# Token rows of expert pairs loaded by an indirect transfer instead of gathered by one-hot products

## The diff under test

For pairs 1 to 7 the token rows come from memory. The scaled rows `htok` (256 x 2048) are stored once to a scratch tensor. TensorE multiplies `hot` with a column of token numbers, which gives the token number of each slot; VectorE writes them out as integers. GpSimd then starts, for each pair, an indirect transfer of 128 rows of 8 KB into one half of `htok`, two pairs ahead. The gather becomes transposes of these rows instead of products with the one-hot matrix. Pair 0 is gathered as before. Where a combine and a gather could meet, the gather's rounds come last, ahead of the down product. The rare branch loads `htok` back first.

```diff
@@ -1965,6 +1965,8 @@
     comb = b.sb(f"comb{l}", [P, 3, T], inner)
     act_g = b.sb(f"act_g{l}", [P, 2, FF], inner)
     uT = b.sb(f"uT{l}", [P, 2, 4, CAP], inner)
+    token = b.sb(f"token_no{l}", [P, 2], inner)
+    rows_at = inner.enter_context(nc.sbuf_tensor(f"rows_at{l}", [P, E // 2], mybir.dt.int32))
     f = b.mixT[:, 0:HP, :].rearrange("p k t -> p (k t)")
     p_x = b.ps(f"p_x{l}", [P, 2, NB], inner)
     p_gu = b.ps(f"p_gu{l}", [P, 2, NB], inner)
@@ -1981,6 +1983,9 @@
     silu, u_ready, t_ready, t_evac = S("silu"), S("u_ready"), S("ut_ready"), S("ut_evac")
     d_act, d_dve = S("down_evac_act"), S("down_evac_dve")
     own_dve, act_clear = S("own_dve"), S("act_clear")
+    token_ready, rows_counted, rows_ready, tokens_stored = (
+        S("token_ready"), S("rows_counted"), S("rows_ready"), S("tokens_stored"))
+    rows_in = [S(f"rows_in{i}") for i in range(2)]
     PAIRS = E // 2
     ROUNDS = 5
     base_use = ring.uses
@@ -2019,33 +2024,50 @@
             pe.wait_ge(hot_first, 1)
             pe.wait_ge(act_clear, 1)
 
-            def gather(pair):
-
-                if pair:
-                    pe.wait_ge(hot_ready, 1)
-                wait(pe, c_evac, 8 * combined[0])
-                wait(pe, g_act, 3 * pair)
-                wait(pe, g_dve, 2 * pair)
-                for r in range(ROUNDS):
-                    if r in (2, 4):
-                        pe.wait_ge(g_act, 3 * pair + r // 2)
-                    if r == 3:
-                        pe.wait_ge(g_dve, 2 * pair + 1)
-                    if r < 4:
+            def gather_round(pair, r):
+
+
+                if r == 0:
+                    wait(pe, c_evac, 8 * combined[0])
+                    wait(pe, g_act, 3 * pair)
+                    wait(pe, g_dve, 2 * pair)
+                    if pair:
+                        pe.wait_ge(rows_in[pair % 2], 16 * ((pair + 1) // 2))
+                if r in (2, 4):
+                    pe.wait_ge(g_act, 3 * pair + r // 2)
+                if r == 3:
+                    pe.wait_ge(g_dve, 2 * pair + 1)
+                if r < 4:
+                    if pair == 0:
                         pe.wait_ge(token_scaled, 2 * (r // 2) + 2)
-                        for j in range(4):
-                            k = 4 * r + j
-                            for tt in range(2):
-                                mm = pe.matmul(p_x[:, r % 2, j * 2 * CAP:(j + 1) * 2 * CAP],
-                                               htok[:, tt, k * P:(k + 1) * P], hot[:, tt, 2 * pair:2 * pair + 2, :],
-                                               start=tt == 0, stop=tt == 1)
-                    else:
-                        pe.wait_ge(hotq_ready, pair + 1)
+                    for j in range(4):
+                        k = 4 * r + j
+                        out = p_x[:, r % 2, j * 2 * CAP:(j + 1) * 2 * CAP]
+                        if pair:
+                            mm = pe.transpose(out, htok[:, pair % 2, k * P:(k + 1) * P], b.ident[:])
+                            continue
                         for tt in range(2):
-                            mm = pe.matmul(p_x[:, 0, tt * P:(tt + 1) * P], hotq[:, tt], b.ident[:],
-                                           start=True, stop=True)
-                    mm.then_inc(g_ready, 1)
-                gathered[0] = pair + 1
+                            mm = pe.matmul(out, htok[:, tt, k * P:(k + 1) * P], hot[:, tt, 0:2, :],
+                                           start=tt == 0, stop=tt == 1)
+                else:
+                    pe.wait_ge(hotq_ready, pair + 1)
+                    for tt in range(2):
+                        mm = pe.transpose(p_x[:, 0, tt * P:(tt + 1) * P], hotq[:, tt].rearrange("p e n -> p (e n)"),
+                                          b.ident[:])
+                mm.then_inc(g_ready, 1)
+                if r == ROUNDS - 1:
+                    gathered[0] = pair + 1
+
+            def row_numbers():
+
+
+                pe.wait_ge(hot_ready, 1)
+                pe.wait_ge(token_ready, 1)
+                for pair in range(1, PAIRS):
+                    for tt in range(2):
+                        mm = pe.matmul(p_t[:, 1, pair:pair + 1], hot[:, tt, 2 * pair:2 * pair + 2, :],
+                                       token[:, tt:tt + 1], start=tt == 0, stop=tt == 1)
+                mm.then_inc(rows_counted, 1)
 
             def gate_up(j):
 
@@ -2068,6 +2090,8 @@
 
             def turn(j):
                 pe.wait_ge(u_ready, j + 1)
+                if j == 0:
+                    pe.wait_ge(rows_ready, 1)
                 wait(pe, t_evac, j)
                 for q in range(4):
                     mm = pe.transpose(p_t[:, q, :], act_g[:, j % 2, q * P:(q + 1) * P], b.ident[:])
@@ -2104,16 +2128,21 @@
 
 
             gathered, combined = [0], [0]
-            gather(0)
+            for r in range(ROUNDS):
+                gather_round(0, r)
+            row_numbers()
             for j in range(E):
                 if j:
                     turn(j - 1)
                 gate_up(j)
+                rounds = []
                 for kind, n in between(j):
-                    if kind == "gather":
-                        gather(n)
+                    if kind == "combine":
+                        combine(n)
                     else:
-                        combine(n)
+                        rounds = [(n, r) for r in range(ROUNDS)]
+                for n, r in rounds:
+                    gather_round(n, r)
                 if j:
                     down(j - 1)
             turn(E - 1)
@@ -2172,15 +2201,32 @@
             pool.memset(act_g[0:C], 0.0).then_inc(act_clear, 1)
             pool.wait_ge(hot_first, 1)
 
-            for pair in range(PAIRS):
-                if pair == 1:
-                    pool.wait_ge(hot_ready, 1)
+            def weighted(pair):
                 wait(pool, g_ready, ROUNDS * pair)
                 for tt in range(2):
                     g = gates[:, tt, 2 * pair:2 * pair + 2].rearrange("p (e o) -> p e o", o=1)
                     ins = pool.tensor_tensor(hotq[:, tt], hot[:, tt, 2 * pair:2 * pair + 2, :],
                                              g.broadcast_to([P, 2, CAP]), ALU.mult)
                 ins.then_inc(hotq_ready, 1)
+
+            def rows_load(pair):
+                pool.wait_ge(g_ready, ROUNDS * max(pair - 2, 0) + 4)
+                pool.indirect_dma_start(htok[:, pair % 2, :], None, d["htok"],
+                                        bass.IndirectOffsetOnAxis(ap=rows_at[:, pair:pair + 1], axis=0)
+                                        ).then_inc(rows_in[pair % 2], 16)
+
+            weighted(0)
+            pool.wait_ge(token_scaled, 4)
+            pool.dma_start(d["htok"].rearrange("(a p) n -> p a n", p=P), htok[:]).then_inc(tokens_stored, 16)
+            pool.wait_ge(hot_ready, 1)
+            pool.wait_ge(tokens_stored, 16)
+            pool.wait_ge(rows_ready, 1)
+            rows_load(1)
+            rows_load(2)
+            for pair in range(1, PAIRS):
+                weighted(pair)
+                if pair + 2 < PAIRS:
+                    rows_load(pair + 2)
 
         @block.vector
         def _(dve):
@@ -2244,6 +2290,9 @@
             one_hot(0, 2).then_inc(hot_first, 1)
             one_hot(2, E).then_inc(hot_ready, 1)
 
+            link(dve.tensor_reduce(token[:, 0:1], b.before[:], AX.X, ALU.add))
+            link(dve.tensor_scalar(token[:, 0:1], token[:, 0:1], -1.0, float(P - 1), ALU.mult, ALU.add))
+            dve.tensor_scalar(token[:, 1:2], token[:, 0:1], float(P), None, ALU.add).then_inc(token_ready, 1)
             link(dve.tensor_scalar(over[:], placed[:], float(CAP), None, ALU.is_ge))
             dve.tensor_reduce(over_n[:], flat(over[:]), AX.X, ALU.add).then_inc(over_summed, 1)
 
@@ -2273,6 +2322,8 @@
                                 ).then_inc(d_dve, 1)
 
             evacuate_gathered(0)
+            dve.wait_ge(rows_counted, 1)
+            dve.tensor_copy(rows_at[:, 1:PAIRS], p_t[:, 1, 1:PAIRS]).then_inc(rows_ready, 1)
             for j in range(E):
                 dve.wait_ge(silu, j + 1)
                 dve.tensor_tensor(act_g[C:P, j % 2, :], act_g[C:P, j % 2, :], p_gu[C:P, j % 2, :], ALU.mult
@@ -2325,6 +2376,7 @@
     silu, u_ready, t_ready, t_evac = S("silu"), S("u_ready"), S("ut_ready"), S("ut_evac")
     d_act, d_dve = S("down_evac_act"), S("down_evac_dve")
     c_ready, c_evac, own_dve, act_clear = S("comb_ready"), S("comb_evac"), S("own_dve"), S("act_clear")
+    tokens_in = S("tokens_in")
 
     def if_over(eng):
         n = eng.value_load(r.over_i[0:1, 0:1], min_val=0, max_val=2 * T)
@@ -2334,6 +2386,7 @@
         @block.sync
         def _(sp):
             with if_over(sp):
+                sp.dma_start(htok[:], d["htok"].rearrange("(a p) n -> p a n", p=P)).then_inc(tokens_in, 16)
                 with sp.Fori(0, PASSES) as p:
                     with sp.Fori(0, E) as e:
                         for q in range(12):
@@ -2348,6 +2401,7 @@
```

(2 more changed lines are left out.)

## The computation

```python
D_MODEL, SEQ, DEPTH, N_EXPERTS, TOP_K, D_EXPERT = 2048, 256, 2, 16, 2, 512

def moe_ffn(h, router_w, router_b, w_gate, w_up, w_down):
    gates = route_grouped_top2(h, router_w, router_b).astype(h.dtype)   # (256, 16), two non-zero a row
    out = jnp.zeros_like(h)
    for e in range(N_EXPERTS):
        u = jax.nn.silu(h @ w_gate[e]) * (h @ w_up[e])
        out = out + gates[:, e:e + 1] * (u @ w_down[e])
    return out

# in each of the two layers, after a mixer:
tokens = (rms_norm(x, norm_ffn[l]) * (1 + sc2) + sh2).reshape(-1, D_MODEL)
f = moe_ffn(tokens, router_w, router_b, exp_w_gate[l], exp_w_up[l], exp_w_down[l])
x = x + gt2 * f[:n_lat].reshape(x.shape)
```

## Baseline

| what | value |
|---|---|
| time, median of 3 runs | 2385.75 us (2384.49 to 2390.53) |
| the profiled execution | 2389.98 us, span 2388.4 us |
| TensorE busy | 2186.8 us (92%) |
| VectorE / ScalarE / GpSimd busy | 879.1 / 446.9 / 206.6 us |
| transfers | 771.29 MB, mean 323 GB/s |
| ring loads of expert weights | 384 of 1024 KB, median 18.4 us from issue to landing |
| gather matmuls | 1024, 123.9 us busy |
| mean granted TensorE clock | 0.96 of full |

### Profiler output for the unedited kernel

The page is one execution under the profiler, slowest core; times in us unless marked ns, Lnnn a source line. Parts: engine busy times, 40 slices in busy tenths (PEclk is TensorE's granted clock), DMA queues, the critical chain, the costliest instruction groups (busy, mean ns, idle before and its releaser), DMA issues. The chain is left out here.

```text
span 2388.4 us, 31783 instructions
## 1 busy us (share of the span) xinstructions
PE 2186.8 (92%) x12668; PEld 1183.0 (50%) x12668; DVE 879.1 (37%) x1859; ACT 446.9 (19%) x891; POOL 206.6 (9%) x401
## 2 busy tenths in 40 slices
PE   7998999999989887888989999999699899999996
PEld 2443344344334445667864444443488754444433
DVE  2045444687757963452121222221321212222222
ACT  2133222222211124430021111110110211111100
POOL 0003222223200001220000000000000000000000
PEclk8898999999979899988999999999899899999999
DMA  9957999998978964819449999999813399999995
GB/s 404 368 220 279 355 351 366 390 349 338 350 275 326 412 253 150 285 39 370 141 162 402 421 421 421 421 421 422 354 55 140 114 405 421 421 421 421 421 421 210
DMA packets 126768, 771.29 MB, mean 323 GB/s; under 512 B 34096, under 2 KB 36096, under 8 KB 39728
## 3 DMA queue, kind: packets, MB, share of 16 engines
q1 hardware_dynamic: 118384, 734.62, 76.4%
q0 software_dynamic: 7184, 34.14, 4.0%
q10 hardware_dynamic: 1072, 0.74, 0.1%
HBM read 727.03 MB, written 42.40 MB: 322 GB/s over the span
## 5 line engine op out<-in xcount | busy, mean ns | idle before, releaser
L2063 PE MATMUL p_gu<-ring,hg 128*64 128x512 f32 x2048 | 447.4, 594 | 4.2 <-DMA ring<-in_experts 4.2
L556 PE MATMUL p_in<-arena 128*128 128x512 f32 (+1 forms) x736 | 291.4, 541 | 6.5 <-DVE rkv L860 6.5
L2063 PEld LDWEIGHTS p_gu<-ring,hg 128*64 128x64 f32 x2048 | 144.7, 137 | 284.0 <-issue 283.8
L2084 PE MATMUL p_d<-ring,uT 128*64 128x512 f32 x1024 | 226.6, 595 | 1.9 <-ACT uT L2148 1.9
L556 PEld LDWEIGHTS p_in<-arena 128*128 128x128 f32 x736 | 134.7, 191 | 170.4 <-issue 165.2
L2278 DVE TENSOR_TENSOR act_g<-act_g,p_gu 64x512 f32<-64x512 f32 x32 | 22.1, 692 | 449.6 <-ACT act_g L2161 449.6
L492 PE MATMUL p_mod<-arena,scol 128*32 128x512 f32 x1088 | 143.3, 610 | 6.7 <-DMA arena<-in_mod_w 6.7
L2084 PEld LDWEIGHTS p_d<-ring,uT 128*64 128x64 f32 x1024 | 71.9, 137 | 137.8 <-issue 134.0
L2100 PE MATMUL p_x<-comb,mixT 128*128 128x256 f32 x512 | 127.6, 392 | 12.2 <-DVE x L2264 5.9
L2039 PEld LDWEIGHTS p_x<-mixT,htok 128*128 128x128 f32 x1024 | 120.8, 197 | 13.7 <-issue 11.4
L2039 PE MATMUL p_x<-mixT,htok 128*128 128x128 f32 x1024 | 123.9, 283 | 2.1 <-DVE mixT L2242 2.1
(11 more groups left out here) (380 smaller groups left out, 2265.8 us busy)
## 6 DMA issues: line engine op xcount, KB each, us to landing
ring<-in_experts SPq DMA_DIRECT2D x384, 1024.0 KB, 18.4
arena<-in_mod_w SPq DMA_DIRECT2D x176, 1024.0 KB, 8.7
arena<-in_w_in SPq DMA_DIRECT2D x35, 1024.0 KB, 7.9
ring<-in_w_out SPq DMA_DIRECT2D x16, 1024.0 KB, 26.1
ring<-in_f_out SPq DMA_DIRECT2D x16, 1024.0 KB, 26.8
scratch_rec<-rec POOLq DMA_DIRECT2D x7, 2180.0 KB, 13.5
arena<-scratch_rec SPq DMA_DIRECT2D x4, 3592.0 KB, 13.3
rec_rc<-scratch_rec SPq DMA_DIRECT2D x4, 3592.0 KB, 16.8
```

The lines of the kernel that those rows point to most:

```text
L556: mm = pe.matmul(p_in[:, bank, 0:cols.stop - cols.start], wring[:, slot, k * P:(k + 1) * P], hT[:, k, cols], start=k == 0, stop=k == KT - 1)
L2063: mm = pe.matmul(p_gu[side * C:side * C + C, j % 2, :], hg[:, (j // 2) % 2, k, (j % 2) * CAP:(j % 2 + 1) * CAP], w[side][:, kk * NB:(kk + ...
L2084: mm = pe.matmul(p_d[rows, cb % 2, :], uT[:, j % 2, q, :], w[:, cb * NB:(cb + 1) * NB], start=q == 0, stop=q == 3)
```

## Forecast, written ahead of the run

Transfers and TensorE both bound the expert layers, transfers slightly later. Row loads 17.4 us, plus row numbers 2, less idle transfers 1.5, give 18 us a layer, 36 for both: 2385.75 + 36 = 2422 us, range 2403 to 2443.

## Measured

The edit cost 1.4% of the run time.

The changed kernel takes 2414.04 us (2410.76 to 2423.57, 4 runs), the kernel before, run beside it, 2385.12 us (2382.53 to 2390.53, 4 runs). The medians differ by 28.9 us. The ratio is 1.0139 with a 95% interval of 1.0115 to 1.0163, so the change costs between 27 and 39 us, clear of the noise. The profiled execution took 2415.41 us, its span is 2413.4 us.

What follows compares the result with a forecast made beforehand.

Steps and rivals of the forecast that it cites:

- The main cause: Expert layers: 1.05 MB of row loads for each of seven pairs add 17.4 us of transfers a layer.
- That 421 GB/s is a limit, not TensorE's demand: Expert layers: full transfers come slightly last, 59.8 us a pair at 421 GB/s against 59.5 us of TensorE.
- The gather's saving: Each of 14 gathers: a 5.2 us chain takes 2.7 us off TensorE, 38 us in all, becoming ring waits.
- The store and the row numbers: Layer start: 2.1 MB store mostly before the first slots are freed; row numbers delay the stream about 2 us.
- idle transfers that the new bytes fill: Early in each layer's stream: idle transfers filled early give back about 1.5 us.
- The other side: Expert layers: row loads fit beside ring loads, 38 us off less 4 us, time 2352 us; faster 0.06.

## Afterwards

### Why the prediction was right, and which term was mis-sized

The forecast was 2422 us in a range of 2403 to 2443; 2414.0 us was measured, slower as forecast.

**The main cause** is the 14.7 MB of token rows on transfers that had no room for them. In the expert stages the transfers were already full: share 1.01 at 421 GB/s, and the 25.2 MB of weights for a pair of experts take 59.8 us at that rate, against 59.5 us of TensorE. The 59.5 us are the time from one gather of the kernel before to the next, which starts at 1350.19 us:

```profile
1290.73 7.49 PE L2039 MATMUL p_x<-mixT,htok 128*128 128x128 f32 x64
```

The change puts 1.05 MB of token rows on the transfers for each of seven pairs in a layer. With the 14 row loads left out of the changed kernel it took 2384.3 us, a ratio of 0.9992 to the kernel before, and the stretch from the first to the last gate product of a layer was 15.4 and 16.2 us shorter than in the changed kernel. With plain loads of the same number and size added to the kernel before, which keeps its slow gathers, it took 2405.1 us, ratio 1.0100 [1.0068, 1.0131]. So the bytes alone cost most of it (20.2 us of 28.9), and the indirect form isn't needed for that.

**That 421 GB/s is a limit, not TensorE's demand.** The step held. With 18.9 MB more to move, the rate stayed at 421 GB/s, and TensorE's waits for the ring rose from 4.2 to 53.7 us. With the ring loads of the kernel before cut to 13/16 of their columns the rate fell to 350 GB/s and the waits vanished. The Trainium skill, DMA: Bandwidth & Descriptors, section Where 436 GB/s comes from, puts the ceiling of the ports of on-chip memory at 435 GB/s. The 421 GB/s here agree with it within 4%. The same section says that for transfers from HBM the HBM side binds, at about 358 GB/s a core; here such loads held 421 GB/s for 400 us at a stretch, and the measurement decides.

**The gather's saving.** The forecast took a chain of transposes and evacuations of 5.2 us where 7.9 us stood, 0.4 us more than the rows it named add up to (3 x 0.6 + 2 x 1.5 = 4.8 us); 4.94 us was measured, so 3.0 us come off TensorE each time. It said that this turns into waits for the ring, and it does: with the row loads left out, and so with nothing but the shorter gather and its preparation, TensorE still waited 21.7 us for the ring and the time stayed that of the kernel before.

**The store and the row numbers.** The 2.1 MB store was to fall ahead of the first freed slots, and it does. It was issued at 1220.1 us and takes 7.1 us to land, 3 us before the first gate product starts at 1230.2 us. The kernel without the row loads still had the store and took no longer than the kernel before. The row numbers take 28 short matmuls, 3.18 us, and the first gate product comes 2.8 and 2.2 us later after the token counts, where 2 us was forecast.

```profile
1220.13 0.79 POOL L2220 DMA_DIRECT2D scratch_htok<-htok  x1
```

```profile
1227.09 3.18 PE L2068 MATMUL p_t<-token_no,mixT 128*128 128x1 f32 x28
1230.20 6.23 PE L2085 MATMUL p_gu<-ring,hg 128*64 128x512 f32 x28
```

**The mis-sized term: idle transfers that the new bytes fill.** The forecast gave back 1.5 us a layer for them, with no row behind that size; about 4 us was right. It had looked at one window of 27 us. There is a hole further on. In the kernel before, TensorE frees no slot while the long gather after the first gate product runs (1247.1 to 1255.0 us), and the transfers dip:

```profile
1248.00:1254.00 6.00, 6.00 (x55) 6.00 (x54) 1.96 (x5) 2.63 (x8) 0.00 (x0) 1.00 1.01 425
1254.00:1260.00 6.00, 6.00 (x36) 2.98 (x36) 1.37 (x4) 1.15 (x4) 0.76 (x2) 1.00 0.76 315
1260.00:1270.00 10.00, 10.00 (x50) 3.31 (x46) 0.00 (x0) 0.46 (x1) 0.00 (x0) 1.00 0.96 365
```

After the change the same stretch is full:

```profile
1240.00:1260.00 20.00, 17.77 (x84) 6.99 (x82) 3.42 (x9) 4.37 (x11) 1.74 (x3) 0.91 1.01 424
1260.00:1280.00 20.00, 20.00 (x96) 6.71 (x94) 1.92 (x2) 1.87 (x3) 0.00 (x0) 1.00 1.01 422
```

From these rows, (421 - 315) / 421 x 6 + (421 - 365) / 421 x 10 = 2.8 us lie in the hole; another 1.4 us lies in the first 8 us after the first gate product starts, where the first row loads run beside the first ring loads and 0.6 MB more was moved than before (61 and 371 GB/s in two windows of 4 us, where 2 and 283 GB/s stood). 17.4 - 4.2 = 13.2 us, and the stretches grew by 13.0 and 13.8 us. With the row numbers the two layers give 13.0 + 2.8 + 13.8 + 2.2 = 31.8 us, where 36 us was forecast. The medians differ by 28.9 us. The difference of 2.9 us is less than the 12 us by which the part ahead of the expert stages varies among the profiled executions; why it varies stays open.

**The other side as the prediction told it** was 2352 us, if the rows had fitted beside the ring loads. With room made by shorter ring loads in both kernels the changed one was 17.4 us faster (2358.2 against 2375.7 us), not the 34 us of that sentence. The granted clock fell after most gathers: nine of the twelve down products right behind a gather took 8.2 to 9.9 us instead of 7.09, 14.6 us lost in all.

### What to carry to other kernels

When the engine has no gaps, look at the transfers' share in the same stretch before you take work off the engine: at a share near 1 the saving becomes waits, and each megabyte that buys it costs its time at the full rate, here 2.4 us, unless it falls where the transfers were idle. Price a trade of compute against bytes by both sums over one period of the loop, here 56.5 us of TensorE against 62.3 us of transfers, and then look window by window for idle transfers at the start of the stage, where new bytes are free. A short chain of transposes with waits in it was also followed by a lower clock on the products behind it.

### What the runs showed of the hardware that was not expected

The gather by products kept TensorE without a gap, and every down product behind a gather took 7.08 or 7.09 us, at a granted clock of 1.00. The gather by transposes, 18 short instructions in 4.94 us with two waits of 1.2 and 1.0 us for ScalarE, can be followed by a lower one: in the changed kernel with shorter ring loads it was 0.50, which is 1.2 GHz of 2.4 GHz, between 1348 and 1350 us, and 1.00 again from 1352 us. Of the twelve down products right behind such a gather, nine were slow there, where TensorE never waited for the ring; seven with the row loads left out (15 waits for the ring); three in the changed kernel (41 waits). The Trainium skill, TensorE: Matmul & The Clock Gate, section Part 4: PE-mode transpose, says that transposes don't count as activity for the full clock in the way that matmuls do. The trace is in line with that, but the two waits inside the gather could do the same, and no run here tells the two apart. The same transposes with the same waits were also followed by products at full clock, so the chain alone does not decide it, and what else does stays open.

An indirect load of 128 rows of 8 KB moved beside the ring at the same total rate as plain loads: 421 GB/s over 400 us with either.
